# Second block of a two-block layer: the delta chunks and their block solve between the q_b and z_b tiles, later top-k rounds, heads and inverse steps woven differently

## The diff under test

- The column groups are read in the order z_a, q_b, z_b (`GROUPS2`), and the preparation of the chunks moves in between the tiles on PE: `turn_bias` after tile n = 1, `rows_of_q` and `sum_g` after 2, `chunk_rows` after 3 to 6, `chunk_scores` after 4 to 7 (now in banks 6 and 7), `select_rows` after 8, `turn_kv` after 8 to 11, the first turns after 10 and 11.
- On DVE chunks, diagonals, all solves and the expands come between the gates of z and the rounds; the 15 rows are selected in the order of `SELECT_AT`. Seven of the 48 rounds move into the joining loop (2, 2, 2 and 1 in its first four steps).
- Instead of six heads ahead of the loop there are two, and `B_HEADS` spreads the other calls over the twelve steps: two each in five of them, one each in the other seven.
- On DVE `b_of(j)` is now `logits_of(j)`, then `probs_of(j - 1)`.
- ACT makes exponentials and sigmoids in another order, so that two more table loads are in its list (ahead of the sigmoids of z_b and of the first head's exponential).
- `same_row` and the w_out rows have other places in memory: the load of the first waits for the index scores (`index_done`), the w_out loads for the last tile. The second and third `uw` wait for one and for all of the later inverses.

The core of the diff, with the places in memory left out but for two:

```diff
-AHEAD = 6
+TILES = 29
+
+B_HEADS = ((2, 3), (4, 5), (6, 7), (8,), (9, 10), (11,), (12,), (13,), (14, 15), (16,), (17,), (18,))
...
-GROUPS2 = (3208, 0, 512, 1024, 1536, 2696, 2056)
+GROUPS2 = (3208, 0, 512, 1024, 1536, 2056, 2696)
...
+            sp.wait_ge(sig("index_done"), 3 * HI)
...
-            sp.wait_ge(sig("chunks_ready"), T)
-            sp.wait_ge(sig("qg_ready"), T)
-            sp.wait_ge(sig("kv_turned"), T)
+            sp.wait_ge(sig("tile_done"), TILES)
...
+                if n == 3:
+                    act.wait_ge(sig("gc_ready"), 1)
+                    A.activation(eg, gc, ACT.Exp)
+                    A.activation(gl, gl, ACT.Exp)
+                    A.activation(egl, egl, ACT.Exp).then_inc(sig("eg_ready"), 1)
+                if 4 <= n < 8:
+                    exp_diff(n - 4)
+                    exp_rows(n - 4)
+                if n >= 8:
+                    scale_k(n - 8)
+                if n == 10:
+                    copy_turned(0)
+                    copy_turned(1)
+            copy_turned(2)
+            copy_turned(3)
...
-            for j in range(AHEAD):
-                b_of(j)
+            act.wait_ge(sig("z_ready"), 8)
+            b_of(0)
+            b_of(1)
             for i in range(JOINS):
-                if i + 2 < T:
-                    copy_turned(i + 2)
                 copy_cross(i)
+                b_of(B_HEADS[i][0])
                 if 2 <= i < MASKED + 2:
                     copy_turned(i - 2 + T)
-                b_of(AHEAD + i)
-                if i == 10:
+                for j in B_HEADS[i][1:]:
+                    b_of(j)
+                if i == 3:
+                    split_out(1)
+                if i == 9:
                     split_out(0)
...
-            for n in range(12):
-                split_tile(8 + n // 2, n % 2)
-                if n == 3:
-                    rows_of_q()
-                    sum_g()
-                if n == 8:
-                    turn_bias()
-                if n in (9, 10):
-                    chunk_rows(n - 9)
-            pe.wait_ge(sig("tile_read"), 29)
-            pe.wait_ge(sig("silu_ready"), 12)
-            pe.wait_ge(sig("gc_ready"), 1)
-            for t in range(T):
-                chunk_scores(t)
-                turn_kv(t)
-                if t + 2 < T:
-                    chunk_rows(t + 2)
...
+            for n in range(12):
+                split_tile(8 + n // 2, n % 2)
+                if n == 1:
+                    turn_bias()
+                if n == 2:
+                    rows_of_q()
+                    sum_g()
+                if 4 <= n < 8:
+                    chunk_scores(n - 4)
+                if 3 <= n < 7:
+                    chunk_rows(n - 3)
+                if n == 8:
+                    select_rows()
+                if n >= 8:
+                    turn_kv(n - 8)
+                if n >= 10:
+                    turn(2 * (n - 10))
+                    turn(2 * (n - 10) + 1)
+            pe.wait_ge(sig("tile_read"), TILES)
...
-            select_rows()
-            for j in range(AHEAD):
-                b_of(j)
-            turn(0)
-            turn(1)
+            b_of(0)
+            b_of(1)
             for i in range(JOINS):
-                if i + 2 < T:
-                    turn(i + 2)
                 cross_of(i)
-                b_of(AHEAD + i)
+                b_of(B_HEADS[i][0])
                 if i:
                     join(nc, pe, m, i - 1, cross, inverseT)
                 if 2 <= i < MASKED + 2:
                     turn(i - 2 + T)
+                for j in B_HEADS[i][1:]:
+                    b_of(j)
             join(nc, pe, m, JOINS - 1, cross, inverseT)
-            b_of(AHEAD + JOINS)
...
-                pe.wait_ge(sig("inverseT_last"), t + 1)
+                pe.wait_ge(sig("inverseT_last"), min(t + 3, T))
...
+            gate_z(0)
+            choices(5)
+            gate_z(1)
+            make_lo(10)
+            choices(5)
+            gate_z(2)
+            choices(4)
+            for t in range(T):
+                scale_q(t)
...
+            gate_z(3)
+            make_lo(11)
+            choices(2)
...
+            choices(3)
...
+            choices(1)
+            chunk(0)
+            make_lo(12)
+            choices(1)
+            dve.wait_ge(sig("chunks_ready"), 1)
+            diff_of(2)
+            chunk(1)
+            diagonal_of(0)
+            choices(2)
+            dve.wait_ge(sig("chunks_ready"), 2)
+            diff_of(3)
+            diagonal_of(1)
+            chunk(2)
+            make_lo(13)
+            choices(1)
+            chunk(3)
+            diagonal_of(2)
+            diagonal_of(3)
+            choices(1)
+            for k in range(8):
+                solve(k)
+            scale_v(0)
+            gate_z(4)
+            for k in range(8, BLOCK - 1):
+                solve(k)
+            scale_v(1)
+            gate_z(5)
             for t in range(T):
-                b1 = 3 + 2 * (t % 2)
-                dve.wait_ge(sig("kk_done"), t + 1)
-                dve.wait_ge(sig("decay_ready"), t + 1)
-                chain.link(V.tensor_tensor(LT[:, t], heads(0), diff[:, t % 2], ALU.mult))
-                V.tensor_tensor(LT[:, t], LT[:, t], heads(b1), ALU.mult).then_inc(sig("LT_ready"), 1)
-                V.tensor_tensor(AT[:, t], heads(1), diff[:, t % 2], ALU.mult).then_inc(sig("chunks_ready"), 1)
-                dve.wait_ge(sig("decay_row_ready"), t + 1)
-                V.tensor_tensor(qgT[:, t], qkvT[:, 0:4, t * P:(t + 1) * P], decay_row[:, t % 2], ALU.mult).then_inc(sig("qg_ready"), 1)
-                scale_v(t)
-                if t + 2 < T:
-                    dve.wait_ge(sig("chunks_ready"), t + 1)
-                    diff_of(t + 2)
-                if t:
-                    diagonal_of(t - 1)
-            diagonal_of(T - 1)
-
-            def solve(k):
-
-                rest_of_row = solved[:, :, k + 1:BLOCK]
-                part = product[:, :, 0:BLOCK - 1 - k]
-                dve.wait_ge(sig("selected"), k + 1)
-                chain.link(V.tensor_tensor(part, solved[:, :, k:k + 1].broadcast_to([P, T * HA, BLOCK - 1 - k]), selected_rows(k), ALU.mult))
-                chain.link(V.tensor_tensor(rest_of_row, rest_of_row, part, ALU.subtract))
-
-            def expand(t):
-
-                V.tensor_tensor(blocks(inverseT[:, t]), solved[:, HA * t:HA * (t + 1), :].unsqueeze(2).broadcast_to([P, HA, BLOCKS, BLOCK]), spread(repeat(in_block, HA), BLOCK), ALU.mult).then_inc(sig("inverseT_first"), 1)
+                expand(t)
+            gate_z(6)
+            scale_v(2)
+            choices(2)
+            gate_z(7)
+            scale_v(3)
+            choices(2)
...
-            for j in range(HB):
-                logits_of(j)
-                for k in range(4 * j, min(4 * j + 4, BLOCK - 1)):
-                    solve(k)
-                probs_of(j)
-            for j in range(HB, AHEAD):
-                expand(2 * (j - HB))
-                logits_of(j)
-                expand(2 * (j - HB) + 1)
-                probs_of(j)
-            for i in range(JOINS):
-                j = AHEAD + i
+            def b_of(j):
+
                 if j < N_B:
                     logits_of(j)
+                if 1 <= j <= N_B:
+                    probs_of(j - 1)
+                if 3 <= j < N_B + 3 and (j - 3) % HB == HB - 1:
+                    gate_b((j - 3) // HB)
+
+            b_of(0)
+            b_of(1)
+            for i in range(JOINS):
+                b_of(B_HEADS[i][0])
                 if i:
                     step(i - 1)
-                if j < N_B:
-                    probs_of(j)
-                if 3 <= j < N_B + 3 and (j - 3) % HB == HB - 1:
-                    gate_b((j - 3) // HB)
-                if i == 3:
+                for j in B_HEADS[i][1:]:
+                    b_of(j)
+                if i < 4:
+                    choices((2, 2, 2, 1)[i])
+                if i == 5:
                     w_out_lo_of(1)
                 if i == JOINS - 1:
                     w_out_lo_of(0)
             step(JOINS - 1)
-            gate_b(T - 1)
```

More of the change, by code:

```diff
@@ L2279, in second_block @@
     iqT = z_b
+    same_row = Place(rest, at_z_b, at_z_b + HB * S).take(BLOCK - 1, P)
     over_rows = Place(rest, m["first_free"], m["first_free"] + 4 * D + LINE)
@@ L2463, in _ @@
             sum_bias(1)
-            for j in range(2, AHEAD + 2):
-                sum_bias(j)
-                if j in (3, 4):
-                    step(j - 3)
+            step(0)
+            step(1)
+            sum_bias(2)
+            sum_bias(3)
             for i in range(JOINS):
@@ L3254, in scale_v, with gate_z @@
                 V.tensor_tensor(u_sb[:, t], heads(7), spread(beta[:, t, :], P), ALU.mult).then_inc(sig("beta_v_ready"), 1)
-            for n in range(8):
+            def gate_z(n):
                 dst = (z_a, z_b)[n // 4][:, n % 4, :]
-                for _ in range(2 + n % 2):
-                    choose(next(rounds))
```

(24 more changed lines are left out.)

170 lines of the change are left out of this document (88 added, 82 removed).

## The computation

```python
def gated_deltanet(qkv, z, b, a, conv_w, a_log, dt_bias, g_norm):
...
    lmat = jnp.where(strict, jnp.einsum('bhnik,bhnjk->bhnij', kb, k) * decay, 0.0)
    tmat = lax.linalg.triangular_solve(lmat + eye, jnp.broadcast_to(eye, lmat.shape),
                                       left_side=True, lower=True, unit_diagonal=True)
    u = jnp.einsum('bhnij,bhnjd->bhnid', tmat, vb)
    w = jnp.einsum('bhnij,bhnjd->bhnid', tmat, kb * jnp.exp(gc)[..., None])
    attn = jnp.einsum('bhnik,bhnjk->bhnij', q, k) * decay
...
def dsa_sparse_attention(q_b, ckv, iq, ik, iw, g_kv, w_uv, rel_bias, z):
...
        score = jnp.where(key_pos[None, None, :] <= t[None, :, None], score, -jnp.inf)
        _, sel = lax.top_k(score, k_top)
...
        p = jax.nn.softmax(logits, axis=-1).astype(kv_sel.dtype)
        return jnp.einsum('bqhk,bqkr->bqhr', p, kv_sel)
...
        mix = jnp.concatenate([o_a, o_b], axis=-1) @ w_out[layer]
        x = x + gate[:, None, :] * rmsnorm_2(mix, g_post[layer])
```

## The kernel as it stood

| what | value |
| --- | --- |
| median of the runs | 1874.47 us (three runs: 1872.19 to 1874.87) |
| profiled execution, own time | 1875.18 us |
| its span in the profile | 1873.4 us |
| mean granted clock of PE | 0.972 of full speed |
| PE busy | 1765.4 us, 94% of the span |
| DVE busy | 1531.8 us, 82% |
| ACT busy | 1132.0 us, 60% |
| POOL busy | 221.8 us, 12% |

### One profiled run, no edit

How to read it: one execution, slowest core, us unless ns; L and a number is a source line. 1 busy time by engine, 2 the same in 40 slices (tenths; PEclk the granted TensorE clock), 3 DMA queues, 4 the chain that set the end, 5 groups by cost and what they waited for, 6 DMA issues and landing times. The chain is left out here.

```text
span 1873.4 us, 24447 instructions
## 1 busy us (share of the span) xinstructions
PE 1765.4 (94%) x8315; PEld 1382.4 (74%) x8316; DVE 1531.8 (82%) x1732; ACT 1132.0 (60%) x1202; POOL 221.8 (12%) x183
## 2 busy tenths in 40 slices
PE   6988979999999999999999999999999899995888
PEld 3555467888888888888888888888875568874686
DVE  5466668999999999999999999999998477896552
ACT  5353327777777777777777777777764555343431
POOL 0140210000100100100100000010064000102300
PEclk9998969999999999999999999999999899997999
DMA  6023739999999999999999999999987412201001
GB/s 208 28 91 121 305 129 361 408 382 386 381 379 386 388 371 382 393 370 382 396 374 375 395 376 380 387 387 370 388 332 257 141 46 89 90 1 68 1 23 45
DMA packets 104453, 504.57 MB, mean 269 GB/s; under 512 B 18881, under 2 KB 36526, under 8 KB 54130
## 3 DMA queue, kind: packets, MB, share of 16 engines
q1 hardware_dynamic: 97346, 478.22, 66.6%
q0 software_dynamic: 7056, 25.69, 3.9%
HBM read 481.32 MB, written 22.55 MB: 269 GB/s over the span
## 5 line engine op out<-in xcount | busy, mean ns | idle before, releaser
L1771 DVE TENSOR_TENSOR part<-ring,part 128x2048 fp32r<-128x2048 f32 x258 | 585.4, 2292 | 36.1 <-ACT part L1471 36.1
L1471 ACT ACTIVATE part<-ring 128x2048 fp32r<-128x2048 f32 x256 | 486.1, 1920 | 133.9 <-PE bank L1624 75.4
L1601 PE MATMUL bank<-part,xT_hi 128*128 128x512 f32 x1536 | 393.0, 398 | 0.0
L1601 PEld LDWEIGHTS bank<-part,xT_hi 128*128 128x128 f32 x1536 | 284.2, 188 | 59.1
L1471 ACT ACTIVATE part<-rest 128x2048 fp32r<-128x2048 f32 x124 | 238.3, 1923 | 107.8 <-PE bank L1601 81.8
L1771 DVE TENSOR_TENSOR part<-rest,part 128x2048 fp32r<-128x2048 f32 x124 | 281.8, 2300 | 1.3 <-ACT part L1471 1.3
L1635 PE MATMUL bank<-part,actT_hi 128*128 128x512 f32 x1024 | 277.9, 393 | 0.7 <-DVE part L1771 0.5
L1635 PEld LDWEIGHTS bank<-part,actT_hi 128*128 128x128 f32 x1024 | 190.5, 189 | 39.2 <-issue 0.9
L1601 PE MATMUL bank<-part,xT_lo 128*128 128x512 f32 x768 | 205.6, 389 | 0.0
L1928 POOL DMA_INDIRECT rest<-h_rows,rest x33 | 82.6, 2503 | 1031.2 <-PE bank L1584 1015.9
L1601 PEld LDWEIGHTS bank<-part,xT_lo 128*128 128x128 f32 x768 | 144.2, 188 | 30.7
(11 more groups left out here) (516 smaller groups left out, 2465.8 us busy)
## 6 DMA issues: line engine op xcount, KB each, us to landing
ring<-in_w_gate_up SPq DMA_DIRECT2D x194, 1024.0 KB, 7.7
ring<-in_w_down SPq DMA_DIRECT2D x66, 1024.0 KB, 6.8
rest<-in_w_gate_up SPq DMA_DIRECT2D x62, 1024.0 KB, 8.2
rest<-in_w_down SPq DMA_DIRECT2D x62, 1024.0 KB, 7.2
expert_rows<-rest SPq DMA_DIRECT2D x31, 512.0 KB, 8.3
ring<-in_w_in SPq DMA_DIRECT2D x14, 1024.0 KB, 5.2
rest<-in_w_ada SPq DMA_DIRECT2D x8, 1536.0 KB, 7.6
ring<-in_w_out SPq DMA_DIRECT2D x16, 512.0 KB, 6.6
```

Of the source, the lines that this page charges most:

```text
L1471: nc.scalar.activation(hi[part(i, c)], raw(i, c), ACT.Copy).then_inc(sig("hi_ready"), counts)
L1601: ins = nc.tensor.matmul(bank[g][:], rows[:, c, :], w[:, g * 512:(g + 1) * 512], start=first, stop=last, skip_group_check=True)
L1771: V.tensor_tensor(lo[part(i, c)], raw(i, c), hi[part(i, c)].bitcast(F32), ALU.subtract).then_inc(sig("lo_ready"), counts)
```

## On the chip

The kernel now needs 0.53% more time.

The changed kernel takes 1885.11 us in the median (six runs, 1880.02 to 1885.49), the kernel before in the same comparison 1873.95 (six runs): a ratio of 1.0053, 95% interval 1.004 to 1.0066. It is slower, by 11.2 us where 4.7 were forecast, and inside the range.

A forecast was written before the change was run, and what follows sets the result against it. VectorE bounds the solve stage, both engines are loaded before it, and heads and inverse steps alternate after. -1.8 us at full clock plus 6.5 for TensorE's clock gives +4.7 on 1875.18: 1879.9, or 1879.2 by the median; range 1869 to 1888.

The forecast's parts named there:

- rival B: Joining loop: TensorE's clock falls a second time where it waits for probs, another +6.5 us, 1885.7; chance 0.13.
- the clock term: Start of the heads: TensorE at the lower clock until about 1733, +6.5 us, bounds nothing and 13.
- the sum without it: Tile stage and loop up to uw at full clock, with the second chunk's wait: -1.8 us, +0.7 contained.
- Stage one: Tile stage up to the first head: first logits at about 1704.6 against 1703.94 now, +0.7 us.
- The solve: VectorE's block solve in the tile stage: some 9.8 us with gaps, hidden by tiles 9 to 11.
- select_rows: TensorE in the tile stage: 5.6 us of work, after a 3.9 us wait for the last diagonal.
- POOL's cost on VectorE: Diagonals in the tile stage: POOL working beside VectorE adds 2.4 us, bounds nothing and 3.2.
- The table load: ScalarE ahead of the first exponential: 1.28 us, 0.5 of it hidden, +0.8; no added drain.
- The rounds: Seven top-k rounds in the loop, 10.5 us, mostly in VectorE's idle time: 2.0 left open, 0 to 10.5.
- The circle: Loop: TensorE logits, VectorE logits, probs, transposes, weighing in sequence for each head, 4.8 us at four blocks.
- the full-clock sum: Heads and inverse steps from the first logits to the first uw, at full clock: 85.3 us.
- What follows uw: Behind the first uw: its second chunk waits for the last inverse, +0.5 us.

The follow-up runs named there:

- the run with the shortened start: The kernel with both edits, plus the last two rounds moved behind early heads, first head's product and table load brought forward: 1845.57 us, ratio 0.9841.
- probs first: The changed kernel with one swap on VectorE, probs(j-1) ahead of logits(j) in a head call: 1856.65 us, ratio 0.9908 to the kernel before.
- both edits: The changed kernel with probs(j-1) ahead of logits(j) and no top-k round in the joining loop: 1850.62 us, ratio 0.9872 to the kernel before.
- the kernel before, swapped: The kernel before with VectorE's joining loop reordered to logits(j), probs(j-1), then the inverse step: 1898.66 us, ratio 1.0124.
- the old weave: The kernel with both edits, but six heads ahead of the loop and about one for each inverse step: 1849.28 us, ratio 0.9855.

## Review

### Why the prediction was right, and where it was not

**Sign and place: right.** Slower, by the loop and not by the tile stage, with TensorE's transposes behind VectorE's probs. 1885.11 lies within 1869 to 1888, but outside the forecast's own 1875 to 1883, and nearer to rival B (1885.7) than to the forecast of 1879.2. The sign hangs on the clock term alone, since the sum without it was -1.8; that term came from another course of the clock than the one measured, so that the sign is in part luck.

**Stage one, forecast +0.7, measured +1.87.** The first logits were forecast for 1704.6 and started at 1705.81. The solve was over at 1686.1, before the last tile, and select_rows waited 3.94 us for the last diagonal, both as forecast. But select_rows then took 7.33 us where 5.6 were taken, with the granted clock at 0.62 behind that wait:

```profile
1671.84 7.33 PE L2920 MATMUL bank<-rest 128*128 128x240 f32 x30 [3.94 <-DVE rest L3306]
```

```profile
1671.00:1680.00 9.00, 8.16 (x39) 7.94 (x40) 7.11 (x18) 0.67 (x2) 0.00 (x0) 0.62 0.01 2
```

The prediction named no clock for stage one (and the terms of VectorE's run there add up to 41.3, not 41.5, which changes little). And the last gate of z took 1.67 us where 0.7 was taken; two of POOL's steps run at that time, and the three gates before it, without POOL, took 0.69 each. VectorE's row and POOL's:

```profile
1700.60 1.67 DVE L3277 TENSOR_TENSOR rest<-rest 128x512 f32<-128x512 f32 x1 [3.11 <-ACT rest L2624]
```

```profile
1699.23 2.50 POOL L2449 TENSOR_TENSOR ring<-ring,rest 128x512 f32<-128x512 f32 x2 [28.55 <-PE bank L2792]
```

I had counted POOL's cost on VectorE for the diagonals only the earlier trace rows, not for the steps; that POOL is the cause was not run apart. The second block itself began 1.09 us earlier than in the profile before (its first matmul at 1459.74 against 1460.83), so that the stage grew by some 3.0 us in truth, and 1.09 of it are hidden in the +1.87.

**The table load: right.** It starts 0.10 us after the first row maximum (1706.46 and 0.15 long) and the exponential 0.02 after its end:

```profile
1706.71 1.28 ACT L2662 ACT_TABLE_LOAD   x1 [3.19 <-DVE rest L3404]
1708.01 0.40 ACT L2662 ACTIVATE rest<-rest 128x128 f32<-128x128 f32 x1
```

ScalarE idled ahead of it, where a drain could hide. In the run with the shortened start it did not: there the sigmoid ends at 1698.02, and the load shown above begins at 1698.04.

```profile
1697.39 0.63 ACT L2624 ACTIVATE rest<-rest 128x512 f32<-128x512 f32 x1
```

So a drain of its own, ahead or behind, is not there; of the 2.66 us that the Trainium skill ("ScalarE: Activation LUTs", What ACT_TABLE_LOAD costs) gives for a switch, the traces show the 1.28 of the load.

**The rounds, forecast 2.0 with bounds 0 to 10.5: right for this kernel.** Taking them out brought 2.0, which is inside the spread of the runs; the delays in the trace, 2.2, say the same, and none is over 1 us. That they cost about 6 once VectorE's order is right (the step from probs first to both edits) the prediction did not see, as it priced them inside the circle only.

**The circle: right as a mechanism.** 4.8 us for four blocks, with a join 0.89, a turn 0.45 and the values 0.89 in between, make 7.0 us from logits to logits; the rows above have 6.91 (1783.27 to 1790.18), and 4.80 from the logits at 1782.10 to the end of the weighing at 1786.90.

**The clock: the term that was mis-sized.** The step was: "I let the lower level (1.2 GHz) last until about 1733", one spell, +6.5. Measured, it came back at about 1719 and fell again in five later places, near 1730, 1754, 1761, 1772 and 1778, each time after a wait of TensorE of 2.2 to 3.0 us and for some 3 to 4 us; other waits of the same size, such as the 2.29 us ahead of 1785.52, led to none. The five places by windows:

```profile
1730.00:1733.00 3.00, 3.00 (x17) 3.00 (x17) 0.53 (x1) 0.29 (x1) 0.00 (x0) 0.53 0.00 0
1753.00:1757.00 4.00, 4.00 (x24) 4.00 (x22) 0.69 (x1) 0.49 (x1) 0.00 (x0) 0.57 0.00 0
1760.00:1764.00 4.00, 3.83 (x20) 3.83 (x21) 0.20 (x2) 0.56 (x2) 0.00 (x0) 0.57 0.00 0
1770.00:1774.00 4.00, 4.00 (x24) 4.00 (x23) 0.69 (x1) 0.69 (x2) 0.00 (x0) 0.57 0.00 0
1777.00:1781.00 4.00, 3.63 (x19) 3.63 (x20) 0.31 (x1) 1.64 (x4) 0.03 (x1) 0.57 0.03 6
```

An estimate of the price is TensorE's busy time times what the clock lacks of 1.00. The 8.11 us at 0.56 up to 1721 give 3.6, the five places 8.1: 11.6 in all, near the 13 that the prediction named as its upper bound. Probs first agrees: it saves 8.9 of busy time, and its own start, 10.14 us at 0.71, still holds 2.9. The run with extra matmuls took 8.1 off the time, with a part of the low start left in it. That is the mechanism of rival B, to which I gave 0.13, in smaller doses, on top of a first spell shorter than forecast. The kernel before had shown one such fall in its joining loop, hidden in the mean of 0.95 that I held against B, so that its trace agreed with B in more than stage two:

```profile
1783.00:1787.00 4.00, 3.99 (x29) 3.70 (x30) 0.37 (x1) 2.60 (x4) 0.00 (x0) 0.61 0.01 4
```

The Trainium skill's account of bursts that start cold after each wait ("TensorE: Matmul & The Clock Gate", HAM oscillation) describes this loop better than my reading of the earlier trace rows did. Its kernel waits for DMA, and for longer than here; the trace agrees with it for five of the nine waits of 2.2 us and more after 1729.

**The rest of the miss.** uw was forecast for 1796.4 and started at 1803.14, 6.7 us later: 1.2 from stage one, 5.1 from the clock (11.6 for 6.5), and 0.4 from the full-clock sum (97.33 less 11.6 is 85.7, forecast 85.3). By this estimate the sum was nearly right. It was made of many small estimates, and only the circle, the rounds and the table load were compared with the runs one by one; errors in the others may cancel. What follows uw, forecast at +0.5, measured -0.99, takes 1.5 of the miss back.

**What the sum hid.** -1.8 at full clock looked like a change that does almost nothing. It was two large terms: VectorE's order costs 28.5 us, 8.9 of them by the clock, and the rest of the change gains 17.3 (1856.65 against 1873.92). The prediction named the order and did not price it against the old one, in which probs(j) came ahead of logits(j+1).

### What to carry to other kernels

In a chain over several engines, let each engine finish the older item before it takes up the newer one where the older one's result is what the next engine's queue waits for; swapping two calls was worth 28.5 us here, more than the restructuring around them. When a change moves a lot and the sum comes out near zero, price its parts against the old kernel one by one. Time that the chain of waits gives to an instruction is only a gain if nothing else waits in its place: the same seven rounds were worth 2.0 us inside the circle, within the spread of the runs, and 6.0 without it.

### What the runs showed of the hardware

Work that nobody reads made a kernel faster: 32 extra matmuls (64 records) in TensorE's waits brought the granted clock to 1.00 from 1720 on and the time down by 8.1 us. A load of ScalarE's tables took 1.28 us with nothing visible around it: 0.02 us after the sigmoid ahead of it, 0.01 before the next instruction. The changed kernel's six runs scatter over 5.5 us; the two shorter ones (1880.02 and 1881.60) have mean granted clocks of 0.973 and 0.972, the other four 0.970 or 0.971, so that the clock was not low for equally long in every run. Profiled executions differ ahead of the second block too: its first matmul starts between 1456.29 (the kernel before, swapped) and 1461.80 (the old weave), so that a difference of a us or two between two traces is read from a mark close by, not from the span's start.
